# A copy and an addition moved ahead of two weight batches in the first pair of each seven-product group

**Profiler page.** One profiled execution on the slowest core, in us unless ns is written; L12 is line 12 of the kernel. 1 busy time (PEld: TensorE's weight loads), 2 busy tenths in 40 slices (PEclk: granted clock), 3 DMA queues, 4 the chain that ended last, 5 costly groups with the idle time before them and its releaser, 6 DMA issues.

```text
span 2676.0 us, 37108 instructions
## 1 busy us (share of the span) xinstructions
PE 2649.5 (99%) x14953; PEld 2317.5 (87%) x14953; DVE 1762.3 (66%) x2177; ACT 1082.7 (40%) x1497; POOL 71.2 (3%) x119
## 2 busy tenths in 40 slices
PE   8999999999999999999999999999999999999999
PEld 7888988888888888888878899988899988888998
DVE  7677563586666765667567776867676654676775
ACT  5555432332223422224465434445343432453433
POOL 1000000000000000000400000000000000000000
PEclk9999999999999999999999999999999999999999
DMA  4111232555565365654212233323233222232322
GB/s 144 63 63 63 74 100 94 183 201 200 200 205 193 132 206 196 216 192 141 81 48 95 95 95 111 98 92 97 93 111 110 95 95 95 85 105 83 122 95 79
DMA packets 257930, 324.33 MB, mean 121 GB/s; under 512 B 5767, under 2 KB 248709, under 8 KB 249605
## 3 DMA queue, kind: packets, MB, share of 16 engines
q1 hardware_dynamic: 245904, 245.12, 28.6%
q0 software_dynamic: 9216, 75.50, 7.6%
q10 hardware_dynamic: 2676, 1.84, 0.2%
HBM read 320.34 MB, written 2.10 MB: 120 GB/s over the span
## 4 chain that ended last, share of the span: by engine, by line
PE 95%; DVE 2%; DMA 1%; ACT 1%; issue 0%; ACTq 0%; DVEq 0%; SPq 0%
PE po L749 18%; PE po L751 18%; PE po L750 17%; PE po L1121 5%; PE po L1123 5%; PE po L1122 5%; PE po L919 2%; PE pm L949 2%; PE po L921 2%; PE po L920 1%; PE po L818 1%; PE po L820 1%; PE po L833 1%; PE po L866 1%; PE po L852 1%; PE po L861 1%
## 5 line engine op out<-in xcount | busy, mean ns | idle before, releaser
L1504 ACT ACTIVATE w_hi<-w_raw 128x1024 fp32r<-128x1024 f32 x326 | 329.6, 1050 | 567.7 <-PE po L751 529.7
L2270 DVE TENSOR_TENSOR w_lo<-w_raw,w_hi 128x1024 fp32r<-128x1024 f32 x364 | 432.7, 1220 | 176.5 <-ACT w_hi L1504 171.0
L749 PE MATMUL po<-b_hi,w_hi 128*128 128x512 f32 x1008 | 392.8, 390 | 0.0
L750 PE MATMUL po<-b_lo,w_hi 128*128 128x512 f32 x1008 | 392.2, 389 | 0.0
L751 PE MATMUL po<-b_hi,w_lo 128*128 128x512 f32 x1008 | 392.2, 389 | 0.0
L749 PE MATMUL po<-a_hi,w_hi 128*128 128x512 f32 x976 | 380.1, 389 | 0.0
L751 PE MATMUL po<-a_hi,w_lo 128*128 128x512 f32 x976 | 379.7, 389 | 0.0
L750 PE MATMUL po<-a_lo,w_hi 128*128 128x512 f32 x976 | 379.7, 389 | 0.0
L751 PEld LDWEIGHTS po<-b_hi,w_lo 128*128 128x128 f32 x1008 | 189.2, 188 | 39.3
L750 PEld LDWEIGHTS po<-b_lo,w_hi 128*128 128x128 f32 x1008 | 189.3, 188 | 39.0
L749 PEld LDWEIGHTS po<-b_hi,w_hi 128*128 128x128 f32 x1008 | 189.3, 188 | 38.8
(11 more groups left out here) (473 smaller groups left out, 5727.4 us busy)
## 6 DMA issues: line engine op xcount, KB each, us to landing
ada_in<-in_w_ada_dram POOLq DMA_DIRECT2D x64, 1152.0 KB, 5.5
w_raw<-in_ffn_wg_dram SPq DMA_DIRECT2D x44, 1024.0 KB, 5.4
w_raw<-in_ffn_wu_dram SPq DMA_DIRECT2D x44, 1024.0 KB, 5.3
w_raw<-in_w_ff_dram SPq DMA_DIRECT2D x32, 1024.0 KB, 5.3
w_raw<-in_ffn_wd_dram SPq DMA_DIRECT2D x32, 1024.0 KB, 5.0
w_raw<-in_w_in_dram SPq DMA_DIRECT2D x27, 1024.0 KB, 5.1
w_raw<-in_ffn_wd_dram SPq DMA_DIRECT2D x16, 768.0 KB, 4.3
w_raw<-in_w_in_c_dram SPq DMA_DIRECT2D x12, 1024.0 KB, 5.1
```

The costliest lines, as they stand in the source:

```text
L749: pe.matmul(o, wh, hi[:, k, :], start=(k == ks[0]), stop=False)
L750: pe.matmul(o, wh, lo[:, k, :], start=False, stop=False)
L1504: act.activation(w_hi[:, s, part], w_raw[:, s, part], ACT.Copy).then_inc(hi_done, 1)
L2270: dve.tensor_tensor(w_lo[:, s, part], w_raw[:, s, part], w_hi[:, s, part].bitcast(F32), ALU.subtract).then_inc(lo_done, 1)
```

**Starting point.**

| what | value |
|---|---|
| time, median of 3 runs | 2678.87 us (2678.52 to 2680.12) |
| profiled execution, its own time | 2677.81 us |
| its span, first to last instruction | 2676.0 us |
| granted TensorE clock, mean | 0.999 |
| TensorE (PE) busy | 2649.5 us, 99% |
| VectorE (DVE) busy | 1762.3 us, 66% |
| ScalarE (ACT) busy | 1082.7 us, 40% |
| chain that ended last | PE 95%, DVE 2%, DMA 1%, ACT 1% |

**Computes.**

```python
def swiglu(h, wg, wu, wd):
    return (jax.nn.silu(h @ wg) * (h @ wu)) @ wd

def second_block(x, c, ...):
    for l in range(2):
        h = modulated_norm(x, norm_g[l, 0], sh1, sc1)
        x = x + 0.5 * g1 * swiglu(h, ffn_wg[l, 0], ffn_wu[l, 0], ffn_wd[l, 0])
        ...
        x = x + g2 * m
        h = modulated_norm(x, norm_g[l, 2], sh3, sc3)
        x = x + 0.5 * g3 * swiglu(h, ffn_wg[l, 1], ffn_wu[l, 1], ffn_wd[l, 1])
```

**Modification.** In pairs with `head`, ScalarE copies the up unit's partial sum for the fourth block (`u3u`) before it rounds the next pair's second and third batch, instead of behind both; VectorE adds the rest of that block (`fourth_block("u", ...)`) before the second batch's residue and the sums that follow, instead of behind them. In all other pairs the order stays. No instruction is added or taken away.

```diff
--- before.py
+++ after.py
@@ -1975,12 +1975,15 @@
                     ahead(2)
                 kept("u2u", 1, 2, "p6u")
                 kept("u3g", 0, 1, "p7g")
-                if head:
-                    ahead(2)
                 if not more:
                     next_hi(un + 2, 0)
-                ahead(3)
-                kept("u3u", 1, 3, "p7u")
+                if head:
+                    kept("u3u", 1, 3, "p7u")
+                    ahead(2)
+                    ahead(3)
+                else:
+                    ahead(3)
+                    kept("u3u", 1, 3, "p7u")
                 ahead(4)
                 act.wait_ge(s_y_pe, y_pe.after("p4g", w))
                 act.activation(ev[:, 0, 2 * QT:3 * QT], first_bank(0), ACT.Silu).then_inc(s_y_act, y_act.one("silu21"))
@@ -3033,6 +3036,7 @@
                 total("s1g")
                 if head:
                     fourth_block("g", ev[:, 0, 3 * QT:4 * QT])
+                    fourth_block("u", hid[:, 3 * QT:4 * QT])
                 lo(2)
                 total("s3u")
                 total("s2u")
@@ -3042,11 +3046,9 @@
                 total("s1u")
                 if not more:
                     weight_lo(un + 2, s=0)
+                lo(3)
                 if not head:
-                    lo(3)
-                fourth_block("u", hid[:, 3 * QT:4 * QT])
-                if head:
-                    lo(3)
+                    fourth_block("u", hid[:, 3 * QT:4 * QT])
                 lo(4)
                 lo(5)
                 lo(6)
```

**Estimate beforehand.** The prediction took TensorE, busy 99% of the span, as the bound: 2678.9 less 1.8 won at three openings plus 13.5 of new waits at six pairs gives 2690.6 us; predicted 2690.5 us, range 2683 to 2694, slower 0.85.

**Effect.** Change in run time: +0.34%.

The change made the kernel slower: 2687.76 us (2687.01 to 2689.41) against 2678.88 us, ratio 1.0034, 95% interval 1.0024 to 1.0044. That is 8.9 us more; the forecast was 11.6 us more, with the time inside its range.

The account below looks back on a forecast made before the run.

Parts of the forecast that it names:

- That TensorE sets the time and only its waits count: In these stages TensorE is busy 99% of the span; ScalarE or VectorE edits count only by making or removing TensorE waits.
- 2.25 us of new waiting at each of the six, 13.5 us: At six pairs opening second and third groups, a later silu product makes TensorE wait about 2.25 us: 13.5 us added.
- The delays behind it: At the six, the second batch's rounding slips by 2.9 us and the silu product ends 2.55 us later.
- That ScalarE's order is what delays: At the six, ScalarE works in order, so rounding behind the copy slips 2.9 us, and VectorE's whole chain with it.
- 0.6 us kept of each 3 us wait at the three openings, 1.8 us: At three feed-forward openings the copy's waits, 8.9 us together, go; 0.6 us of each 2.94 stays won: 1.8 us.
- The rival of the forecast: VectorE's later product is absorbed at the six and three waits vanish whole: 2670.0 us; chance of faster 0.06.

**Why the prediction was right, and where its sum was off.**

The main cause of the measured 8.9 us is as forecast. In the first pair of each feed-forward's second and third group, six in all, ScalarE and VectorE reach the moved copy and addition before TensorE has finished the block that both need, and stand idle for 2.5 us; the second weight batch, whose data were there, waits behind them. TensorE then waits for what comes late, the silu of the gate unit and VectorE's product. With the new order at these six alone the kernel took 2693.52 us, 13.7 us more than the kernel before in the same comparison; with the new order at the other three alone it took 2674.23 us, 5.6 us less.

Point by point:

- That TensorE sets the time and only its waits count: right as far as it went. VectorE's and ScalarE's work is the same, 1762.4 and 1082.6 us busy, and the time moved by TensorE's waits and by its clock.
- 2.25 us of new waiting at each of the six, 13.5 us: right. TensorE's matmuls show two new delays, 0.93 us on the silu and 1.27 us on the product, 2.2 us at each of the six, 13.2 us. The forecast had put them into one wait on the product. The delays behind it came out as forecast too: beside TensorE's work the second batch's rounding was 2.9 us late (forecast 2.9) and the product 2.4 us (forecast 2.55).
- That ScalarE's order is what delays: only in part. With the rounding alone put back ahead of the copy the kernel took 2686.48 us, only 1 to 2 us less, because VectorE's addition holds the residue back by itself: TensorE still lost 1.6 us at each of the six. With both behind the second batch it took 2673.62 us. ScalarE's new order with VectorE's old one was not run, so what ScalarE's order does alone stays open. The Trainium skill (PSUM — Partial Sum Buffer, "Engine vs sequencer instructions") says that the queues of ScalarE and VectorE are strictly first in, first out; the trace agrees: at the first of the six pairs the rounding began at 1581.93 us, right behind the copy at 1581.65 that had kept ScalarE idle for 2.50 us.
- 0.6 us kept of each 3 us wait at the three openings, 1.8 us: right for the waits, wrong for what an opening is worth. Where the new order stood at the openings alone, TensorE's matmuls came out 0.43 and 0.45 us earlier at the first two, and the whole kernel gained 5.6 us.

The step that failed is this last term, mis-sized: 1.8 us in the sum, 5.6 us measured. A wait of 3 us can also cost clock, which the forecast had at nothing. In the kernel before, after the third of these waits, the granted clock fell from 1.00 to 0.50 for 3.4 us, and the matmuls from there to the next up unit took 1.5 us longer than after the first opening, where the clock had stayed at 1.00. Which of the three waits is followed by it differs: the kernel with the new order at the six alone, in which the three 3 us waits also stand, showed it at the first and the third opening. Over 25 executions of the kernel before, the mean granted clock was 0.997 to 0.999; in all 8 executions of the changed kernel, which waits 1.2 us at most in these pairs, it was 1.000. Within those 25 the time goes with the clock: on average 2678.5 us in the 12 at 0.999, 2680.3 us in the 7 at 0.998 and 2682.9 us in the 6 at 0.997, some 2.2 us for each 0.001. At that slope their mean of 0.9982 costs about 4 us (an estimate). The kernel with the new order at the openings alone agrees: 5.6 us less 1.4 us of waits leaves 4.2 us for the clock. With 13.2 us lost at the six, and 1.4 and 4.2 us won at the openings, the sum is 7.6 us beside the measured 8.9 (interval 6.4 to 11.8); 0.8 us more was lost in the traced execution at one single wait, at 2515 us.

The rival of the forecast, that VectorE's lateness would be absorbed, did not happen. When the late product was moved ahead of two weight residues, TensorE's nine waits of 1.1 us reappeared at VectorE's next step and the kernel took 2693.45 us: VectorE's queue, busy nearly without a break from there on, did not make up the 2.5 us.

**What to carry to other kernels.**

Before a step is moved ahead in the order of an engine, look at when its own input is ready, at every place that the edit touches: here it was in time at three pairs and 2.5 us too early at six, and the work behind it that was ready had to wait. Put ready work ahead of a step that still waits; with both steps just behind the second batch the same edit was 6.2 us faster than the kernel before instead of 8.9 us slower. And price a TensorE wait with the clock after it, by the granted clock of the stretch behind the wait, not by its length alone.

**What the hardware showed that was not expected.**

Single waits of 3 us in a TensorE that is otherwise busy 99% of the span were enough for a fall of the granted clock to 0.50. It was seen at three of six such waits, one in the trace of the kernel before and two in that of the kernel with the new order at the six pairs alone. In the kernel whose ScalarE rounded the second batch ahead of the copy again, a wait of 1.85 us was followed by it as well (0.50 from 2391.4 to 2393.0 us). None followed the waits of 1.2 us and less in the trace of the changed kernel; but one of ten executions of the kernel with the new order at the openings alone, whose trace shows waits of 1.2 us at most, had a mean clock of 0.999, and it was the slowest of the ten, 2677.13 us against a median of 2674.23; of that execution there is no trace, so after what its clock fell stays open. Where TensorE's clock fell, it did so between 1.1 us before the restart and 1.5 us after it. The Trainium skill (TensorE: Matmul & The Clock Gate, "Part 1: The HAM clock gate") says that the clock has two levels, set by how busy TensorE has been lately; the traces agree in the levels, 1.00 and 0.50 in stretches that lie within one.
